# Hybrid attention step on eight cores: key columns between the scoring pairs, low parts of the weights on VectorE, ten block slots, selection steps dealt by unit

**Trace summary.** How to read it: one execution, slowest core, us unless ns; L and a number is a source line. 1 busy time by engine, 2 the same in 40 slices (tenths; PEclk the granted TensorE clock), 3 DMA queues, 4 the chain that set the end, 5 groups by cost and what they waited for, 6 DMA issues and landing times.

```text
span 487.8 us, 7578 instructions; the slowest of 8 cores (478.1 to 487.8 us)
## 1 busy us (share of the span) xinstructions
PE 440.8 (90%) x2943; PEld 381.2 (78%) x2943; DVE 211.4 (43%) x570; ACT 159.0 (33%) x272; POOL 118.4 (24%) x100
## 2 busy tenths in 40 slices
PE   2999999759959999958999989996999999999993
PEld 2889898539758875526777767895999999999992
DVE  0691356596786776477755466213210111000003
ACT  2761333542554566353652156211201111000000
POOL 3784225411343424432222340004000000000002
PEclk9999879957979999987999979997889999999997
DMA  7864344221411120370000399079477877750001
GB/s 202 237 169 131 105 137 140 86 86 50 140 44 44 44 89 0 128 101 1 1 1 1 94 301 331 33 230 327 139 236 246 242 256 244 253 201 1 0 1 48
DMA packets 23306, 62.44 MB, mean 128 GB/s; under 512 B 4824, under 2 KB 9064, under 8 KB 23272
## 3 DMA queue, kind: packets, MB, share of 16 engines
q1 hardware_dynamic: 21232, 60.37, 39.7%
q10 hardware_dynamic: 2040, 1.60, 1.2%
HBM read 60.72 MB, written 1.24 MB: 127 GB/s over the span
## 4 chain that ended last, share of the span: by engine, by line
PE 42%; issue 38%; DVE 10%; ACT 3%; POOL 3%; DMA 2%; ACTq 1%; DVEq 0%; POOLq 0%
PE wide L1289 8%; PE wide L1290 8%; PE wide L1291 8%; PE wide L1312 3%; PE wide L1337 3%; DVE score L1036 3%; PE wide L1376 2%; ACT junk L607 2%; DMA w_iw_raw<-in_w_iw 2%; PE wide L1474 1%; PE wide L1325 1%; PE wide L1311 1%; PE wide L1336 1%; PE wide L1355 1%; ACTq L537 1%
## 5 line engine op out<-in xcount | busy, mean ns | idle before, releaser
L1289 PE MATMUL wide<-w_hi_lo,x_hi_lo 128*128 128x512 f32 (+1 forms) x160 | 65.5, 410 | 0.0
L1290 PE MATMUL wide<-w_hi_lo,x_hi_lo 128*128 128x512 f32 (+1 forms) x160 | 64.2, 401 | 0.0
L1291 PE MATMUL wide<-w_hi_lo,x_hi_lo 128*128 128x512 f32 (+1 forms) x160 | 63.8, 398 | 0.0
L453 POOL TENSOR_TENSOR w_hi_lo<-w_raw_early,w_hi_lo 128x1024 fp32r<-128x1024 f32 x18 | 44.7, 2491 | 57.3 <-ACT w_hi_lo L449 57.3
L607 ACT ACTIVATE junk<-score,key 128x1024 bf16<-128x1024 f32 x32 | 36.7, 1146 | 35.6 <-DVE key L922 35.6
L758 POOL TENSOR_TENSOR r_columns<-mean_squares,minus_half 128x1 f32<-128x1 f32 (+1 forms) x6 | 3.2, 549 | 180.7 <-DVE mean_squares L1241 180.7
L1325 PE MATMUL wide<-h_gained,w_raw_x 128*128 128x144 f32 x288 | 42.0, 314 | 2.9 <-ACT h_gained L725 2.9
L1325 PEld LDWEIGHTS wide<-h_gained,w_raw_x 128*128 128x128 f32 x288 | 40.9, 214 | 3.4 <-issue 2.5
L1289 PEld LDWEIGHTS wide<-w_hi_lo,x_hi_lo 128*128 128x128 f32 (+1 forms) x160 | 28.5, 178 | 10.0 <-issue 0.8
L1291 PEld LDWEIGHTS wide<-w_hi_lo,x_hi_lo 128*128 128x128 f32 (+1 forms) x160 | 28.5, 178 | 9.6
L1312 PE MATMUL wide<-x_hi_lo,w_hi_lo 128*128 128x288 f32 x96 | 32.5, 417 | 3.2 <-ACT relued L636 3.2
(11 more groups left out here) (271 smaller groups left out, 900.7 us busy)
## 6 DMA issues: line engine op xcount, KB each, us to landing
w_raw_mid<-in_w_blocks SPq DMA_DIRECT2D x30, 512.0 KB, 6.4
w_raw_early<-in_w_blocks SPq DMA_DIRECT2D x27, 512.0 KB, 3.4
w_raw_x<-in_w_blocks SPq DMA_DIRECT2D x27, 512.0 KB, 4.9
w_raw_late<-in_w_blocks SPq DMA_DIRECT2D x15, 512.0 KB, 5.3
x_in<-in_x_p SPq DMA_DIRECT2D x7, 512.0 KB, 5.2
near<-toeplitz_scratch SPq DMA_DIRECT2D x8, 128.0 KB, 5.1
x_own<-in_x_p SPq DMA_DIRECT2D x1, 512.0 KB, 6.4
barred<-in_barred SPq DMA_DIRECT2D x1, 512.0 KB, 4.1
```

Source lines behind the costliest of these rows:

```text
L453: kind.tensor_tensor(w[1][:, ring_slot(b)], raw(b), w[0][:, ring_slot(b)].bitcast(F32), ALU.subtract).then_inc(w_lo[by_pool(b)], 1)
L1289: nc.tensor.matmul(out, lhs[0], rhs[0], start=first, stop=False)
L1290: nc.tensor.matmul(out, lhs[0], rhs[1], start=False, stop=False)
L1291: return nc.tensor.matmul(out, lhs[1], rhs[0], start=False, stop=last)
```

**Starting point.**

| quantity | before |
|---|---|
| time, median of 2 runs | 491.71 us (491.1 to 492.33) |
| the profiled execution, its own time | 489.41 us |
| its span on core 0, the slowest core | 487.8 us |
| spans of the eight cores | 478.1 to 487.8 us |
| mean granted TensorE clock, core 0; the others | 0.916; 0.930 to 0.949 |
| busy PE, DVE, ACT, POOL | 440.8, 211.4, 159.0, 118.4 us |

**Computes.**

```python
def hybrid_layer(x, ret_s0, past_k, past_v, past_ki, w_in, w_out, w_up, w_down,
                 g_pre_mix, g_post_mix, g_pre_ffn, g_post_ffn, rel_bias):
    a = rms_norm(x, g_pre_mix)
    proj = a @ w_in
    rq, rk, rv, rg, aq, ak, av, iq, ik, iw = jnp.split(proj, SPLIT_OFFSETS, axis=-1)
    o_ret, s_new = retention_mixer(rq, rk, rv, rg, ...)
    o_att = sparse_attend(aq, iq, iw, pos, k_all, v_all, ki_all, rel_bias, n_sel)
    mix = jnp.concatenate([o_ret, o_att], axis=-1) @ w_out
    h = x + rms_norm(mix, g_post_mix)
    f = rms_norm(h, g_pre_ffn) @ w_up
    f = jnp.square(jax.nn.relu(f)) @ w_down
    y = h + rms_norm(f, g_post_ffn)

def sparse_attend(q, qi, w, q_pos, k, v, ki, rel_bias, n_sel):
    idx = jax.nn.relu(jnp.einsum('bqhd,bsd->bqhs', qi, ki) * (IDX_DIM ** -0.5))
    score = jnp.einsum('bqhs,bqh->bqs', idx, w * (IDX_HEADS ** -0.5))
    score = jnp.where(admissible[None], score, -jnp.inf)
    sel_score, sel = lax.top_k(score, n_sel)
    ...
```

**Change tried.** The attention keys' products are cut into 24 chunks (three column groups of eight) and issued three ahead of the scoring, two behind each pair, the last group after it; a scoring pair waits for its own query pair alone. All low parts but one block's are made on VectorE; GpSimd no longer takes part. Two more slots for blocks lie in a region that was the input's buffers, and a table says which block takes which slot; eight blocks are split before the values are kept. A unit's blocks are now split inside its selection steps (high part ahead of ScalarE's count, low part between VectorE's count and its settling), the 44 steps are dealt out anew, and all four gate blocks come behind the keys' and values' blocks, one gate behind each of the units 0 to 3. The constants are loaded three blocks later.

```diff
-IK, AV, IQ, AK, AQ, RG_FIRST, KV_FIRST, RG_REST, RQ, KV_SECOND, OUT, UP, DOWN, BLOCKS = (
-    0, 1, 2, 6, 7, 11, 12, 16, 19, 23, 27, 35, 35 + FF, 35 + 2 * FF)
+IK, AV, IQ, AK, AQ, KV_FIRST, RG, RQ, KV_SECOND, OUT, UP, DOWN, BLOCKS = (
+    0, 1, 2, 6, 7, 11, 15, 19, 23, 27, 35, 35 + FF, 35 + 2 * FF)
...
+RING_SLOTS = (4, 0, 6, 7, 5, 1, 2, 3, 8, 9, 0, 4, 5, 6, 7, 1, 2, 3, 1, 0, 1, 2, 3, 4, 5, 6, 7)
...
-    return b % RING if b < RQ else (b - RQ) % RING
+    return RING_SLOTS[b]
...
-    return b in (1, 3, 5, 7, 9) if b < 10 else b not in (20, 22, 24, 26)
+    return b == AV
...
-    plan = {("ik", 0): [6, 7], ("iq", 0): [8], ("iq", 1): [9], ("iq", 2): [10], ("iq", 3): [11], ("ix", 2): [12],
-            ("ix", 6): [13], ("ix", 10): [14], ("ak", 0): [15], ("aq", 3): [16], ("kv", 0): [17], ("kv", 1): [18],
-            ("kv", 3): [19], ("kv", 4): [20], ("kv", 5): [21], ("kv", 6): [22], ("rq", 0): [23, 24, 25, 26]}
-    return plan
+    return {("iq", 0): [11], ("ix", 2): [12], ("ix", 6): [13], ("ix", 10): [14], ("aq", 3): [15], ("kv", 0): [16],
+            ("kv", 1): [17], ("kv", 2): [18], ("kv", 3): [19], ("kv", 4): [20], ("kv", 5): [21], ("kv", 6): [22],
+            ("rq", 0): [23, 24, 25], ("rq", 1): [26]}
...
-    slots = [("aq", 2), ("aq", 3)] + [("kv", i) for i in range(TILES) for _ in range(2 + (i % 3 == 0))]
-    slots += [("rq", i) for i in range(2) for _ in range(2)]
-    slots += [("kv", i) for i in range(TILES, KV_UNITS - 2) for _ in range(2 + (i % 3 == 0))][:SELECT_STEPS - len(slots)]
+    steps = [(("aq", 3), 2), (("kv", 0), 1)] + [(("kv", i), 3 if i < 4 else 2) for i in range(1, TILES)]
+    steps += [(("rq", 0), 1), (("rq", 1), 2)] + [(("kv", i), n) for i, n in enumerate((2, 3, 3, 1, 3, 3, 4), TILES)]
+    slots = [slot for slot, n in steps for _ in range(n)]
     assert len(slots) == SELECT_STEPS
...
+    w_more = place_in(region, "w_hi_lo_more", [P, 2, 2, D], F32R)
...
-    barred = place_in(region, "barred", [P, SEQ])
...
+    barred = nc.alloc_sbuf_tensor_at("barred", [P, SEQ], F32, offset=top - 2 * SEQ)
...
-                        + [(q_done, PAIRS + m + 1) for m in range(PAIRS)] + [(g_done, 1)] + [(kv_done, TILES)] * 4
-                        + [(g_done, m + 2) for m in range(PAIRS - 1)] + [(rq_done, 2)] * 4 + [(kv_done, KV_UNITS)] * 4)[b]
+                        + [(q_done, PAIRS + m + 1) for m in range(PAIRS)] + [(kv_done, TILES)] * 4
+                        + [(g_done, m + 1) for m in range(PAIRS)] + [(rq_done, 2)] * 4 + [(kv_done, KV_UNITS)] * 4)[b]
...
+        def part(i, b):
+            slot = ring_slot(b)
+            return w[i][:, slot] if slot < RING else w_more[:, slot - RING, i]
...
         def split_hi(act, b):
             raw_landed(act, b)
-            if b >= RING:
+            if ring_slot(b) >= RING:
...
+                act.wait_ge(x_lo, TILES)
+            elif before_in_ring(b) is not None:
                 act.wait_ge(*last_use(before_in_ring(b)))
-            nc.scalar.activation(w[0][:, ring_slot(b)], raw(b), ACT.Copy).then_inc(w_hi, 1)
+            nc.scalar.activation(part(0, b), raw(b), ACT.Copy).then_inc(w_hi, 1)
...
             eng.wait_ge(w_hi, b + 1)
-            kind.tensor_tensor(w[1][:, ring_slot(b)], raw(b), w[0][:, ring_slot(b)].bitcast(F32),
+            kind.tensor_tensor(part(1, b), raw(b), part(0, b).bitcast(F32),
                                ALU.subtract).then_inc(w_lo[by_pool(b)], 1)
...
-        def splits_lo(eng, kind, slot, pool):
-            for b in splits.get(slot, ()):
-                if by_pool(b) == pool:
-                    split_lo(eng, kind, b)
...
-                if b == IQ + 3:
+                if b == AQ + 1:
...
-            for b in (2, 3):
+            for b in range(2, AQ + 3):
...
-            for b in (4, 5):
-                split_hi(act, b)
+            split_hi(act, AQ + 3)
...
+                blocks = [*splits.get(slot, ())]
...
+                    if blocks:
+                        split_hi(act, blocks.pop(0))
...
                                          accum_out=c_sum[:, 1:2]).then_inc(sl_act, 1)
+                for b in blocks:
+                    split_hi(act, b)
...
                     nc.scalar.activation(kT[0][:, groups[g]], kf[:, g], ACT.Copy).then_inc(k_hi, 1)
-                    split((n, g))
-                    select((n, g))
                 act.wait_ge(k_new, first // 2 + 1)
...
-            for b in range(2, 6):
-                if by_pool(b):
-                    split_lo(pool, nc.gpsimd, b)
...
-            def split(*slots):
-                for slot in slots:
-                    splits_lo(pool, nc.gpsimd, slot, True)
...
-            split(*[("ik", g) for g in range(2)], *[("iq", m) for m in range(PAIRS)], *[("ix", j) for j in range(16)], ("ak", 0),
-                  *[("aq", m) for m in range(PAIRS)])
...
-            split_lo(dve, nc.vector, 4)
+            split_lo(dve, nc.vector, AQ + 3)
...
                     count(s)
+                    if blocks:
...
+                        split_lo(dve, nc.vector, blocks.pop(0))
                     if s < BIT_STEPS:
...
                         settle_rank(s - CLASSIFY - 1)
+                for b in blocks:
+                    split_lo(dve, nc.vector, b)
...
-            def keys(n, first, banks, new):
+            def keys(first, banks, new):
                 for g in range(2):
...
                     nc.vector.tensor_tensor(kf[:, g], banks[g], rs[:, groups[g]], ALU.mult).then_inc(k_raw, 1)
+                for g in range(2):
                     dve.wait_ge(k_hi, first + g + 1)
...
                                             ALU.subtract).then_inc(k_lo, 1)
-                    split((n, g))
-                    select((n, g))
                 dve.wait_ge(k_done, 3 * (first // 2) + 3)
...
             dve.wait_ge(scale_kept, 3)
-            keys("ik", 0, (bank[5], bank[6], bank[7][:, P:MINE]), kiS)
-            def queries_low(m, n, new):
+            keys(0, (bank[5], bank[6], bank[7][:, P:MINE]), kiS)
+            def queries_low(m, n):
                 dve.wait_ge(q_hi, n + 1)
                 nc.vector.tensor_tensor(qT[1][:, m], aqf[:, m, 0:P], qT[0][:, m].bitcast(F32), ALU.subtract).then_inc(q_lo, 1)
-                nc.vector.tensor_copy(new[:, NEW * m:NEW * (m + 1)], aqf[:, m, P:MINE]).then_inc(q_new, 1)
...
+            def queries_new(new):
+                nc.vector.tensor_copy(new[:].rearrange("p (m n) -> p m n", m=PAIRS), aqf[:, :, P:MINE]).then_inc(q_new, 1)
...
                 nc.vector.reduce_sum(aqf[:, m], halves(bank[iq_bank[m]]), axis=AXIS_X).then_inc(q_raw, 1)
-                queries_low(m, m, iqS)
-                split(("iq", m))
+                if m:
+                    queries_low(m - 1, m - 1)
+                    split(("iq", m - 1))
+            dve.wait_ge(q_raw, PAIRS)
+            queries_low(PAIRS - 1, PAIRS - 1)
+            queries_new(iqS)
...
                                                    ALU.add).then_inc(added, 1)
+                split(("ix", j))
                 if j == 8:
...
-            keys("ak", 2, bank[0:3], kS)
+            keys(2, bank[0:3], kS)
...
-                queries_low(m, PAIRS + m, aqS)
-                split(("aq", m))
-                select(("aq", m))
+                if m:
+                    queries_low(m - 1, PAIRS + m - 1)
+            queries_low(PAIRS - 1, 2 * PAIRS - 1)
+            queries_new(aqS)
+            select(("aq", PAIRS - 1))
...
-            gate(0)
...
-                split(("rq", i))
...
-                split(("kv", i))
...
-                if i in (1, 2, 3):
+                if i < PAIRS:
...
+            def key_chunk(n):
+                g, c = divmod(n, DC)
+                mm = three(bank[g][:, 0:rows_of(SAMPLE) if g == 2 else 512],
+                           [v[:, ring_slot(AK), P * c:P * (c + 1)] for v in w], [v[:, c, groups[g]] for v in xx], c == 0, c == DC - 1)
+                if c == DC - 1:
+                    mm.then_inc(k_done, 1)
...
             pe.wait_ge(scale_kept, 3)
-            for g in range(3):
-                columns(bank[g][:, 0:rows_of(SAMPLE) if g == 2 else 512], AK, groups[g]).then_inc(k_done, 1)
...
-            pe.wait_ge(k_new, 1)
+            wait_low(pe, AK)
+            for n in range(3):
+                key_chunk(n)
             pe.wait_ge(k_lo, 2)
-            pe.wait_ge(iw_kept, 2)
-            pe.wait_ge(q_lo, PAIRS)
-            pe.wait_ge(q_new, PAIRS)
             def both_heads(banks, m, cols, done):
...
                     pe.wait_ge(relued, j - 2)
+                else:
+                    pe.wait_ge(q_raw, j + 2)
+                if j < HEADS:
+                    pe.wait_ge(q_lo, j // 2 + 1)
                 both_heads((score_bank(j), score_bank(j + 1)), j % HEADS // 2, groups[j // HEADS], scored)
+                for n in range(j + 3, min(j + 5, 2 * DC)):
+                    key_chunk(n)
                 if j == 4:
+                    pe.wait_ge(k_new, 1)
```

(31 more changed lines are left out.)

**Effect.** The edit saved 3.9% of the run time.

| | before | changed |
|---|---|---|
| first chip: median | 490.95 us (10 runs) | 471.22 us (12 runs) |
| ratio there, 95% interval | 1 | 0.9612 (0.9565 to 0.966) |
| second chip, for the experiments: median | 487.59 us (7 runs) | 465.81 us (4 runs) |
| ratio there | 1 | 0.957 (0.9528 to 0.9613) |
| third chip, for four of the experiments: median | 495.12 us (7 runs) | not run there |

The change makes the kernel 3.9 to 4.3% faster. The forecast was 467 us, from 456 to 482.

A forecast was written before the change was run, and what follows sets the result against it. The prediction took TensorE to bound the kernel, with three stretches where it stands still for another engine. Filling them returns about 28 us and VectorE's low parts cost 4: 491.7 - 28.4 + 4, about 467 us, range 456 to 482.

The forecast's parts named there:

- The key products between the scoring pairs: While scores are added: key chunks fill TensorE's hole, returning 6.4 us idle plus 2.7 and 4.6 us of clock.
- the clock term: Scoring stretch: with the clock kept up, about 2.7 us of the busy 5.6 and 4.6 us of the next 12 return.
- Slow additions: Score additions on VectorE: they lose the contention with GpSimd, 2.69 us against 0.76; no separate gain was stated.
- The two later holes: TensorE's waits at 132 to 144 and 204 to 220 us: return 5.9 and 6.0 us idle, 1.6 and 1.2 of clock.
- The second hole: At 204 to 220 us, four blocks split ahead of the selection steps: 6.0 us idle and 1.2 of clock return.
- the first hole: At 132 to 144 us, TensorE waits for the first rotated keys: 5.9 us idle and 1.6 of clock return.
- The low parts on VectorE: Selection stretch: twelve or so more at up to 1.2 us each, about half hidden; 4 us come back as waits.
- The early low parts: Before the indexer queries: low parts made early should hide behind the values' products, so no loss was booked.
- The strongest way to the other side: From 105 us the selection chain bounds, TensorE waits in every unit, 494 us; chances 0.1 within 2%, 0.04 slower by over 2%.

**Why the prediction was right in its time, and which of its steps missed.**

The forecast was 467 us, 24.7 less than before. Measured were 471.22 us against 490.95 (ratio 0.9612, 0.9565 to 0.966), and 465.81 against 487.59 us on a second chip (ratio 0.957, 0.9528 to 0.9613): 20 to 22 us less. The main cause is the one forecast, that TensorE no longer stands still while the scores are added and in the units of retention keys and values. It is shown by stretches of TensorE's time, as medians of the eight cores: from the indexer queries to the first unit 53.4 us became 42.8, and the 18 units' 154.9 us became 138.2. Of these 27.3 us, 6.1 were lost again by a new wait ahead of them. One gate block of about 2.0 us also moved from the first of these stretches into the second, so for equal work they won about 8.6 and 18.7 us.

Some of the figures below are of edits of the changed kernel. Those with the key products, the old dealing, the low parts or the constants put elsewhere ran on a third chip. There a kernel that leaves the units alone took 139.7 us for them, against 138.2 of the changed kernel on the second chip, so a gain in the units is given as a span.

- **The key products between the scoring pairs were forecast to return 13.7 us** (6.4 idle, 7.3 of clock). The mechanism holds, the size was too large. With all key products put back ahead of the scoring, that stretch took 50.5 us instead of 42.8, which is 7.7 us, and TensorE was idle for 5.9 us of it (core 3). So the clock term was the wrong one, and for two reasons. It was read on core 0, the slowest, which alone had its clock down for long: at 108 to 120 us 0.62 was granted there and 0.93 to 0.99 on the other seven cores. (On core 0 itself the stretch went from 57.9 to 42.0 us, or 13.9 us won for equal work, as forecast.) And it took for granted that the clock stays up once TensorE is busy. After the change TensorE is busy for all of 96 to 108 us on every core, and the granted clock is still 0.75 to 0.80 on four of them; that costs about 1 us, as the stretch took 43.1 to 43.4 us on these four and 42.0 to 42.4 on the others.

Core 3 of the kernel before, at 108 to 120 us:
```profile
108.00:120.00 12.00, 11.74 (x80) 10.56 (x80) 7.88 (x18) 2.96 (x6) 2.39 (x1) 0.94 0.17 51
```
- **Slow additions were put beside that as a further gain.** Before, additions of 0.76 us took 2.69 us while GpSimd made a low part. They all take 0.75 us now, but with the low parts given back to GpSimd and slow additions of up to 2.70 us with them, the stretch up to the first unit took 43.3 us instead of 42.8. Between key products the additions are hardly waited for.
- **The two later holes were forecast to return 14.7 us, and there was more in them.** They are closed: in the kernel before TensorE waited 5.9 us for the first state's product and 6.9 us for one behind the query units, now 1.8 us in all of the units. The second hole was read up to 220 us and went on behind that, with the clock at 0.57:

Core 0 of the kernel before, at 216 to 228 us, and core 3 of the changed kernel there:
```profile
216.00:228.00 12.00, 7.04 (x26) 5.64 (x27) 9.81 (x39) 4.76 (x9) 2.68 (x4) 0.57 0.03 4
```
```profile
216.00:228.00 12.00, 12.00 (x59) 9.29 (x59) 6.79 (x32) 7.65 (x14) 2.70 (x4) 1.00 0.00 1
```
The new dealing is one half of the cause. With the old numbers of steps and all blocks ahead of them, put back alone, the units took 148.1 us, 8.4 to 9.9 more, with waits of 3.7 and 4.2 us where the holes had been. With the new numbers and only the blocks split ahead of the steps they took 141.4 us, and the first hole stayed closed. So one step instead of three ahead of the first rotation closed that hole. The numbers as a whole are worth about 6.7 us (148.1 - 141.4), and splitting the blocks inside the steps 1.7 to 3.2 us.
- **The low parts on VectorE were booked as a cost of 4 us, and this step is wrong in its sign.** They are the other half of the cause. With 12 low parts given back to GpSimd the kernel took 481.52 us (ratio 0.973, 0.9657 to 0.9803) and the units 148.3 us, 8.6 to 10.1 more. The forecast counted VectorE's work (1.23 us a block) and not what it suffers when GpSimd does it. The kernel before shows this:

VectorE's and GpSimd's instructions before, core 0 (start, duration):
```profile
126.97 1.34 DVE L907 TENSOR_TENSOR c_diff<-c_sum,goal 128x2 f32<-128x2 f32 x1 [1.31 <-ACT junk L607]
128.34 2.32 DVE L918 SCALAR_TENSOR_TENSOR drop<-c_diff,flip 128x2 int32<-128x2 int32 x1
130.70 0.16 DVE L922 SCALAR_TENSOR_TENSOR key<-drop,key_on 128x2 int32<-128x2 int32 x1
```
```profile
125.88 4.76 POOL L453 TENSOR_TENSOR w_hi_lo<-w_raw_early,w_hi_lo 128x1024 fp32r<-128x1024 f32 x2 [8.85 <-ACT w_hi_lo L449]
```
Two operations on 128x2 cells take 1.34 and 2.32 us while GpSimd subtracts two blocks, and the next one, started when GpSimd is done (125.88 + 4.76 = 130.64), takes 0.16. The selection is a chain of such small operations, so a low part on GpSimd can hold it up by as much as its own length. The Trainium skill, "SBUF — State Buffer", section "SBUF: two separate sides", says that VectorE with two inputs in SBUF and a GpSimd operation that reads SBUF take one port pair as an exclusive lock for a whole instruction, and that the loser blocks. These rows agree with that rule: the operation of 2.32 us ends at 130.66 us, with GpSimd's subtraction. With the 12 low parts given back, the first units, each with one on GpSimd, followed each other by 9.1 us instead of 8.0, and GpSimd's rotations stood waiting for VectorE and not behind GpSimd's own low parts.
- **The early low parts "should hide behind the values' products": this step failed too.** TensorE waited 2.7 to 6.5 us for the values, with the clock at 0.57 around it on core 3, and the indexer queries began at 71.0 us instead of 64.9. The reason isn't the eight blocks' work on VectorE. The last of them had its transfer issued behind the constants', ScalarE waited 7.3 us for it, and the values' copies stand behind it in ScalarE's order. With the constants issued one block later and nothing else changed, the copies began at 55.60 us instead of 63.26 and the queries at 64.3 us, where three other kernels on that chip, with the constants as in the changed one, had them at 69.5 to 70.7. The ratio to the kernel before was 0.9432 (0.9388 to 0.9477).
- **The strongest way to the other side, a selection chain that becomes the bound, didn't come.** In the units VectorE is busy for up to 11.01 of 12 us (180 to 192 us, core 3), with TensorE busy for all of them, and TensorE waits for 1.8 us in all of the units.

So the time was close by some luck, as misses in both directions nearly cancel. The two later holes and the low parts were put at 14.7 - 4 = 10.7 us together and brought 16.7, with a gate block more to do; the scoring was put at 13.7 us and brought 10.6, 2.0 of it only because that gate block moved away; and 6.1 us were lost where nothing was expected. What the two new slots for blocks, the eight early blocks apart from the constants, and a pair's wait for its own queries alone are worth was not measured apart.

**What to carry to other kernels.**

A load moved between two engines isn't priced by its own duration alone: ask what else runs on both while it runs, above all chains of tiny operations. When more work is put ahead of a step that others wait for, look at the issue order of its transfers, not only at the engines' load; one line of that order was worth 5 to 7 us here. Read a term from more than one core and past the end of the hole: here one core's clock made one term too large, and a row that stopped at 220 us made another too small. And when a piece of work moves from one stretch to another, take it out before the stretches are compared.

**What the hardware showed that was not expected.**

A VectorE operation on 128x2 cells took 2.32 us beside a GpSimd subtraction, and 0.16 us without it. And a TensorE without a pause can still have its clock lowered: in the changed kernel the granted clock fell from 1.00 to 0.50, that is to 1.2 GHz, in the middle of busy stretches (core 3):
```profile
100.00:102.00 2.00, 2.00 (x20) 1.72 (x16) 1.79 (x3) 1.08 (x2) 0.00 (x0) 1.00 0.65 244
102.00:104.00 2.00, 2.00 (x15) 2.00 (x14) 1.32 (x3) 0.00 (x0) 0.00 (x0) 0.67 0.00 0
104.00:106.00 2.00, 2.00 (x10) 2.00 (x10) 0.00 (x0) 0.00 (x0) 0.00 (x0) 0.50 0.00 0
```
Just ahead of it, from 100.3 to 103.3 us, TensorE does the 24 products with 16 columns of the keys' last group, each of which counts as about 0.27 us busy because they overlap. With the constants issued later this group came some 7 us earlier, and so did the fall (0.92 at 94 to 96 us, then 0.50). But these products don't bring the fall every time. Core 4 of the same execution does them from 100.6 to 103.4 us and keeps its clock, as do three other cores:
```profile
102.00:104.00 2.00, 2.00 (x19) 2.00 (x20) 1.65 (x3) 0.00 (x0) 0.00 (x0) 1.00 0.02 6
104.00:106.00 2.00, 2.00 (x15) 1.41 (x13) 0.00 (x0) 0.00 (x0) 0.00 (x0) 1.00 0.00 0
```
In the kernel before, core 3 did them from 84.4 to 87.1 us with the clock at 1.00 up to 94 us. What makes the clock fall on some cores and not on others is open.
